# The last tile's PSUM banks and first convolution tap in a streaming-encoder layer

**Profiler page.** How to read it: one execution, slowest core, us unless ns; L and a number is a source line. 1 busy time by engine, 2 the same in 40 slices (tenths; PEclk the granted TensorE clock), 3 DMA queues, 4 the chain that set the end, 5 groups by cost and what they waited for, 6 DMA issues and landing times.

```text
span 3509.8 us, 55782 instructions; the slowest of 8 cores (3481.1 to 3509.8 us)
## 1 busy us (share of the span) xinstructions
PE 3072.5 (88%) x16755; PEld 1332.4 (38%) x16755; DVE 2274.8 (65%) x4129; ACT 2439.5 (70%) x3337; POOL 264.7 (8%) x260
## 2 busy tenths in 40 slices
PE   5896757788999989988998999989998999899778
PEld 2453444433333333333333333333333333333333
DVE  4782268737874687368835883579457945795596
ACT  4454458778778877786878787878797879786411
POOL 0000000000120012000200020002100200021011
PEclk9998878899999999999999999999999999999999
DMA  7889864743425432443343333423342335233442
GB/s 216 176 193 209 226 98 84 145 157 114 115 85 168 126 103 87 153 124 106 94 155 125 109 106 123 151 73 116 128 170 80 116 109 167 57 98 103 142 115 95
DMA packets 463258, 448.87 MB, mean 128 GB/s; under 512 B 30024, under 2 KB 431576, under 8 KB 459864
## 3 DMA queue, kind: packets, MB, share of 16 engines
q1 hardware_dynamic: 439056, 418.95, 39.4%
q0 software_dynamic: 23744, 26.32, 6.1%
q10 hardware_dynamic: 168, 0.04, 0.0%
HBM read 416.95 MB, written 80.74 MB: 142 GB/s over the span
## 4 chain that ended last, share of the span: by engine, by line
PE 65%; ACT 11%; issue 10%; DVE 7%; DMA 6%; SPq 1%; ACTq 0%; DVEq 0%; POOL 0%; POOLq 0%
PE pp L1285 7%; PE pp L1202 7%; PE pp L1015 6%; PE pp L1288 5%; PE pp L1211 5%; PE pp L1298 4%; PE pp L1271 4%; PE pp L1019 4%; PE pp L1024 3%; PE pp L1153 3%; PE pp L1011 3%; PE pp L1161 3%; PE pp L1059 2%; ACT att_mem L1457 2%; ACT att_mem L1449 2%
## 5 line engine op out<-in xcount | busy, mean ns | idle before, releaser
L1442 ACT ACTIVATE att_mem<-pp 128x1024 bf16<-128x1024 f32 (+2 forms) x576 | 549.0, 953 | 435.2 <-PE pp L1271 296.2
L1457 ACT ACTIVATE att_mem<-pp 128x1024 bf16<-128x1024 f32 (+2 forms) x576 | 548.9, 953 | 81.9 <-PE pp L1288 78.0
L1805 DVE TENSOR_TENSOR att_mem<-att_mem 128x1024 bf16<-128x1024 bf16 (+3 forms) x512 | 336.6, 658 | 374.6 <-ACT att_mem L1449 367.6
L1449 ACT ACTIVATE att_mem<-att_mem 128x1024 bf16<-128x1024 bf16 (+2 forms) x576 | 567.0, 984 | 0.4
L2039 POOL TENSOR_TENSOR work<-work 128x512 bf16<-128x512 f32 x176 | 227.8, 1325 | 2571.4 <-ACT work L1549 2524.6
L1202 PE MATMUL pp<-work 128*128 128x512 bf16 x1408 | 366.8, 383 | 22.9 <-DVE work L1979 14.1
L1285 PE MATMUL pp<-att_mem,ntri 128*128 128x512 bf16 (+3 forms) x1152 | 338.9, 377 | 43.1 <-ACT att_mem L1449 40.4
L1015 PE MATMUL pp<-work 128*128 128x512 bf16 x1408 | 364.6, 382 | 0.0
L1969 DVE TENSOR_SCALAR work<-pp,cols 128x512 f32<-128x512 f32 x352 | 285.5, 811 | 102.0 <-PE pp L1015 99.1
L1298 PE MATMUL pp<-att_mem 128*64 128x512 bf16 (+3 forms) x1152 | 228.7, 391 | 107.0 <-ACT att_mem L1457 104.7
L1288 PE MATMUL pp<-att_mem,nones 128*128 128x512 bf16 (+2 forms) x1088 | 315.6, 373 | 0.0
(11 more groups left out here) (261 smaller groups left out, 4521.1 us busy)
## 6 DMA issues: line engine op xcount, KB each, us to landing
work<-up_bf SPq DMA_DIRECT2D x176, 512.0 KB, 5.4
work<-x SPq DMA_DIRECT2D x64, 512.0 KB, 7.9
work<-w_in_bf SPq DMA_DIRECT2D x32, 1024.0 KB, 8.0
work<-down_bf SPq DMA_DIRECT2D x32, 1024.0 KB, 5.2
work<-w_out_bf SPq DMA_DIRECT2D x16, 1024.0 KB, 6.7
work<-xq_bf SPq DMA_DIRECT2D x16, 1024.0 KB, 5.7
work<-xo_bf SPq DMA_DIRECT2D x16, 1024.0 KB, 5.6
out<-work SPq DMA_DIRECT2D x32, 512.0 KB, 3.8
```

The costliest lines, as they stand in the source:

```text
L1442: act.activation(out=e_sb[n % 2][:, :, c0:TT], in_=pz[:, :, c0:TT], func=AF.Exp).then_inc(*up("act_e", n))
L1449: act.activation(out=sp_sb[n % 2][:, :, c0:TT], in_=e_sb[n % 2][:, :, c0:TT], func=AF.Ln, bias=1.0).then_inc(*up("act_sp", n))
L1457: act.activation(out=w_sb[n % 2][:, :, c0:TT], in_=pz[:, :, c0:TT], func=AF.Exp).then_inc(*up("act_w", n))
L1805: dve.tensor_tensor(out=rn[:, :, c1:TT], in0=ro[:, :, c1:TT], in1=s_[:, :, c1:TT], op=ALU.add).then_inc(*up("dve_R", n))
```

**Timings so far.**

| what | value |
|---|---|
| time, three runs | median 3515.45 us (3510.31 to 3892.87) |
| profiled execution | 3511.34 us, span 3509.8 us on the slowest core |
| spans of the eight cores | 3481.1 to 3509.8 us |
| busy over the span | TensorE 88%, VectorE 65%, ScalarE 70%, GpSimd 8% |
| last tile's up taps c1, c2, c3 on VectorE | 44 each, mean 837, 776, 775 ns |
| last tile's halo copies on VectorE | 44, mean 185 ns |

**Computes.**

```python
merged = gate_attn * (o_attn @ w_branch_attn[l]) + gate_ssm * (o_ssm @ w_branch_ssm[l])
x = x + rms_norm(merged @ w_out[l], norm_mix_post[l])
h = rms_norm(x, norm_xa_pre[l])
xa = memory_cross_attention(h, mem_n, xa_wq[l], xa_wk[l], xa_wv[l], xa_wo[l])
x = x + rms_norm(xa, norm_xa_post[l])
h = rms_norm(x, norm_ffn_pre[l])
f = conv_ffn(h, ffn_w_up[l], ffn_conv_w[l], ffn_conv_b[l], ffn_w_down[l])
x = x + rms_norm(f, norm_ffn_post[l])

def conv_ffn(h, w_up, conv_w, conv_b, w_down):
    up = h @ w_up                       # 1024 -> 2 * 2816
    up = causal_depthwise_conv(up, conv_w, width=3) + conv_b
    gate, val = jnp.split(up, 2, axis=-1)
    return (jax.nn.gelu(gate) * val) @ w_down
```

**Change tried.** In the last tile, the fills from the first output-projection fill on rotate over all eight banks. A bank that no dense fill held before waits for the end of the last attention step's output (`dve_oa`). In the same tile, c1 of every up fill is an Identity activation with scale and bias on ScalarE, behind the fill and, as before, behind the product that frees the destination; VectorE's c2 waits for it. The model that lays out the order is told of ScalarE's new unit. Tiles 0 to 6 are as before.

```diff
--- before.py
+++ after.py
@@ -456,7 +456,9 @@
         rest.append(u)
     assert not casts, casts
     P.holder = {}
-    P.banks(rest, [5, 6, 7])
+    wide = rest.index(("fill", "out", NT - 1, 0, 0))
+    P.banks(rest[:wide], [5, 6, 7])
+    P.banks(rest[wide:], [0, 1, 2, 3, 4, 5, 6, 7])
     rest = first[done:] + rest
     first = first[:done]
 
@@ -514,7 +516,7 @@
 ATTENTION = ("av", "qk", "w", "ez", "ln", "ew", "r", "oa")
 SP_LINES = (("kv",), ("oast", "oald"), ("ldw",), ("out", "xld"), ("side",), ("osst",))
 PE_US = {"ga": 1.73, "gs": 1.73, "ba": 0.86, "bs": 0.86, "out": 1.73, "tr": 0.53, "xs": 1.73, "xt": 0.53, "xo": 1.73, "up": 1.73, "dn": 1.73, "V": 1.06, "y": 1.85, "yt": 1.06, "glu": 0.86}
-ACT_US = {"gelu": 0.48, "yc": 0.57, "gt": 0.57, "gx": 0.57, "gl": 0.95, "ge": 0.95, "pl": 0.41, "pn": 1.56, "xx": 0.90, "ge4": 1.75}
+ACT_US = {"c1": 0.57, "gelu": 0.48, "yc": 0.57, "gt": 0.57, "gx": 0.57, "gl": 0.95, "ge": 0.95, "pl": 0.41, "pn": 1.56, "xx": 0.90, "ge4": 1.75}
 DVE_US = {"rot": 1.25, "scan": 1.41, "unr": 1.30, "gy": 0.96, "gm": 1.99, "pq": 1.40, "pr": 1.19, "px": 0.66, "th": 1.13, "xm": 0.90, "xn": 1.41, "xe": 0.60, "c1": 0.72, "c2": 0.66, "c3": 0.72, "ch": 0.09}
 SP_US = {"uld": 2.1, "kv": 1.4, "gains": 1.5, "side": 1.1}
 SP_KB = {"uld": 512, "osst": 512, "ldw": 1024, "gains": 1536, "side": 1536, "oast": 128, "oald": 512, "out": 512, "xld": 512}
@@ -635,7 +637,7 @@
             while win * 3.4133 < t + us:
                 busy[win] = busy.get(win, 0.0) + min(t + us, (win + 1) * 3.4133) - max(t, win * 3.4133)
                 win += 1
-        if e == "act" and us and u[0] != "yc":
+        if e == "act" and us and u[0] not in ("yc", "c1"):
             s = "gelu" if u[0] in GELU_SET else "exp"
             if s != table:
                 table, t = s, t + 1.3
@@ -986,6 +988,9 @@
     def os_name(t):
         return ("osst%d" % (t % 2 if t < NT - 1 else 0), t)
 
+    def behind_attention(key):
+        return [("dve_oa", NT - 1, 3)] if key[0] in ("out", "xs", "xo", "tr", "xt", "up", "dn") and key[1 if key[0] != "tr" else 2] == NT - 1 else []
+
     def bank(*key):
         return ps[bank_of[key]]
 
@@ -1033,7 +1038,7 @@
                     pe.wait_ge(*w)
             else:
                 base = key[:4] if k == "dn" else key
-                for w in need("pe", *freed(prior[base])):
+                for w in need("pe", *(freed(prior[base]) or (behind_attention(base) if prior[base] is None else []))):
                     pe.wait_ge(*w)
                 o = bank(*base)
                 g = group_of(key)
@@ -1541,6 +1546,14 @@
                     x = act.activation(out=Pm[tb % 2][:, 2 * hp + hh, :], in_=bank("xs", t, tb, hp)[:, 256 * hh:256 * hh + 256], func=AF.Exp, scale=SC,
                                        bias=nmx[:, c:c + 1], accum_out=sm[:, c:c + 1])
                 x.then_inc(*up("act_xx", t, tb, hp))
+            elif k == "c1" and a[0] == NT - 1:
+                t, n = a
+                f, v = n // 2, n % 2
+                chunk = f + 22 * v
+                co = cg[(f // 4) % 2][:, f % 4, :] if v == 0 else cv[:, f % 8, :]
+                for w in need("act", ("pe_f", "up", t, f, v), ("pool_am", t, f - 8) if f >= 8 else None):
+                    act.wait_ge(*w)
+                act.activation(out=co, in_=bank("up", t, f, v), func=AF.Identity, scale=convw[:, 2, chunk:chunk + 1], bias=convb[:, chunk:chunk + 1]).then_inc(*up("act_tap", n))
             elif k == "ge4":
                 t, b = a
                 nf = min(4, 22 - 4 * b)
@@ -1963,12 +1976,14 @@
                 chunk = f + 22 * v
                 co = cg[(f // 4) % 2][:, f % 4, :] if v == 0 else cv[:, f % 8, :]
                 src = bank("up", t, f, v)
-                if k == "c1":
+                if k == "c1" and t == NT - 1:
+                    pass
+                elif k == "c1":
                     for w in need("dve", ("pe_f", "up", t, f, v), ("pool_am", t, f - 8) if f >= 8 else None):
                         dve.wait_ge(*w)
                     dve.tensor_scalar(out=co, in0=src, scalar1=convw[:, 2, chunk:chunk + 1], scalar2=convb[:, chunk:chunk + 1], op0=ALU.mult, op1=ALU.add).then_inc(*up("dve_ffn", "c1", t, n))
                 elif k == "c2":
-                    for w in need("dve", ("dve_ffn", "c1", t, n)):
+                    for w in need("dve", ("dve_ffn", "c1", t, n) if t < NT - 1 else ("act_tap", n)):
                         dve.wait_ge(*w)
                     dve.scalar_tensor_tensor(out=co[:, 1:TT], in0=src[:, 0:TT - 1], scalar=convw[:, 1, chunk:chunk + 1], in1=co[:, 1:TT], op0=ALU.mult, op1=ALU.add).then_inc(*up("dve_ffn", "c2", t, n))
                 elif k == "c3":
```

**Forecast.** The prediction took VectorE to bound the last tile's up-projection before and TensorE after the change. Gains of 17 us there, 1 in the last convolution and 2 in the cross-attention sum to 20: 3515 - 20 = 3495 us, range 3482 to 3509.

**Effect.** New time over old: 0.9972, so close to no change.

The changed kernel took 3506.57 us in the median of 16 runs, the kernel before 3514.72 us; the ratio is 0.9972, interval 0.9961 to 0.9983, so about 10 us less (3515 x 0.0028). The forecast was 20 us less. The ratio leaves out the runs of either kernel in which the cores of one die or of both had a lower granted clock and the kernel took up to 11% longer; the medians hold them all.

A forecast was written before the change was run, and what follows sets the result against it.

The forecast's parts named there:

- The cost of a fill on VectorE: Last tile's up-projection: VectorE's 2.09 us per fill loses the 0.72 us first tap, leaving 1.37, perhaps about 1.6.
- The up stage: Last tile's 44 up-projection fills: pace passes from VectorE to TensorE at 1.73 us each, 76 us, 17 us less.
- The feed of weights: Up-projection rival: weights stay below the needed 151 GB/s (121 before), stage stays near 93 us, about 3,520 us; held unlikely.
- The GELUs on ScalarE: Last tile's up-projection: eight banks absorb the roughly 2 us for which a GELU delays a tap.
- Less backlog at the end: Last tile's last convolution: it starts with less backlog, 1 us gained.
- The down-projection: Last tile's down-projection: already TensorE's, so nothing gained.
- The banks in the cross-attention: Last tile's cross-attention: a dependency chain that more banks don't shorten; freeing of banks given 2 us.
- The tap on ScalarE: Last tile's up-projection: 44 taps on ScalarE at an estimated 0.6 us each, 26 us beside its 3.82 per 30.
- The rival with a table loaded again for each change between tap and GELU: Up-projection: ScalarE's table reloads starve VectorE, stage stays at 93 us or slightly more, about 3,520 us; held unlikely.

**Why the prediction was wrong.**

The forecast was 3495 us, 20 less; measured are 0.9972 of the time before, about 10 less. The direction and the bottleneck were right; about half of the gain was given back behind the stage that gave it. The main cause is the place of the GELUs in ScalarE's order, ahead of taps that VectorE waits for: it cost 4.9 us of delay behind the stage (12.1 us against 7.2 with the GELUs two taps later), and the longer idle time of TensorE was followed by a lower clock.

- **The cost of a fill on VectorE.** The step said that one fill costs VectorE 2.09 us before, and that without its first tap 1.37 us are left, perhaps 1.6. Measured: 1.58. Right.
- **The up stage.** The step said that it becomes TensorE's at 1.73 us per fill, 17 us shorter. Measured: 93.4 to 77.9 us, 15.5 shorter, with TensorE busy in 30.00 of 30 us. Right, and 1.5 us short in size. The feed of weights rose from 121 to 151 GB/s and held nothing up.
- **The GELUs on ScalarE.** The step said that eight banks absorb the 2 us for which a GELU delays a tap. This is the step that failed, and the main cause of the lost half. The banks absorb it for TensorE, and so the stage looks finished on time; they absorb nothing for VectorE. In ScalarE's fixed order a GELU of four chunks stands ahead of the taps of the next fills, and it waits for VectorE's last correction of its block. Once VectorE is a little behind, ScalarE sits idle before each GELU (3.1 us at the second, 5.6 at the fifth) with filled banks waiting; then VectorE sits idle for the GELU and the tap behind it, 1.93 us. Eight fills thus cost VectorE 14.64 us against TensorE's 13.82, and with 3.20 us lost at the first GELU, where the table is loaded, the second tap of VectorE's last fill begins 7.0 us after the last up matmul instead of 2.0. The first down matmuls that need the end of the convolution start 12.1 us after the last up fill instead of 6.9. With nothing changed but the place of those GELUs, two taps later, that distance was 7.2 us, the last tile took 202.5 us instead of 208.6, and the ratio to the kernel before was 0.994 (interval 0.9918 to 0.9962). The Trainium skill (PSUM — Partial Sum Buffer, Engine vs sequencer instructions) calls the queues of ScalarE and VectorE strict FIFO; by that rule a ready tap cannot pass a waiting GELU, and the trace agrees: four to six taps ran back to back behind each.
- **Less backlog at the end.** The step gave this 1 us of gain. It was 5.2 us of loss, for the same reason. It was worked out from the time of one fill, without adding up what each block of eight leaves behind.
- **The down-projection.** The step said that nothing changes there. It got 2.1 us longer (34.7 to 36.8). TensorE idled 8.7 us ahead of it instead of 2.8, and in the 9 us behind the gap the granted clock was 0.72, a mix of the 1.2 and the 2.4 GHz level, where it was 1.00 before.
- **The banks in the cross-attention.** The step gave them 2 us. In the changed kernel it was 0.8. With the eight banks alone the kernel took 0.9999 of the time before (0.9973 to 1.0026), with 1.7 us less in the cross-attention and 2.9 more in the down-projection behind a longer gap. With the tap alone, on three banks, it took 0.9988 (0.997 to 1.0006), 4.9 us less in the last tile; with both the last tile is 8.7 us shorter, and with the banks alone it was 2.0 us longer, so here the banks are worth having only once the tap is off VectorE.
- **The tap on ScalarE.** The estimate was 0.6 us each. One is 0.78 us long, and in a row each costs 0.66 us from start to start (four in 2.77 us). Beside the GELUs ScalarE is still busy for only 15.9 of 30 us, so this decided nothing. The rival with a table loaded again for each change between tap and GELU did not come: one load of 1.28 us in the whole stage. The Trainium skill (ScalarE: Activation LUTs, Table sets: the hidden batching unit) says that identity comes with every set, and the trace agrees.

The sum of what happened in the last tile: -15.5 for the up stage, +5.2 for VectorE's lag, +2.1 for the down-projection at a lower clock, -0.8 and -0.3 for the rest, -9.3 by stretches and -8.7 as the median of the whole. Against the forecast of -20 that is 1.5 us less from the up stage, 6.2 from VectorE's lag (+5.2 where -1 stood), 2.1 from the down-projection and 1.2 from the cross-attention; the end gave 0.3 more.

VectorE's pace was tested too. Its third tap now waits directly for the second, which takes time; with the third tap put behind the next fill's second, a fill cost 1.38 instead of 1.58 us, but the wait behind each GELU grew from 1.93 to 2.77 us and the down matmuls that need the end of the convolution started 13.3 us after the last up fill, not earlier than the 12.1. So the pace was not the cause.

**What to carry to other kernels.**

When a step of a pipeline moves to another engine, look at what already stands in that engine's fixed order: a unit that waits for the consumer, put ahead of units that the consumer waits for, costs a round trip each time (1.93 us here), even if the engine is half idle. Compare the period of a whole block on each engine and not that of one unit, and carry the backlog to the end of the stage; buffers hid it here from the producer only, and the work behind the stage then waits for all of it. An idle gap of TensorE can cost more than its own length: here the stretch behind 8.7 us of idling took 2.1 us longer, at a lower clock.

**What the runs showed of the hardware.**

- The low clock after a gap came at shorter gaps than I had expected. TensorE's idle time before the first down matmuls that need the end of the convolution, and the time from there to the end of the last down fill: 2.8 us idle, 34.7 us (one core 36.2) in the kernel before; 2.7 us idle with the tap on ScalarE and three banks, 34.7 us on four cores and 36.4 on four; 3.7 us idle with the GELUs two taps later, 36.4 us on all eight; 8.7 us idle with the change, 36.1 to 37.5; 9.9 us idle with the third tap behind the next fill's second, 36.7 to 37.2; 13.5 us idle with the banks alone, 37.3 to 37.6. Why cores of one run part at the same gap was not settled.
- Up to the last tile, cores with the same program and equal amounts of data drift apart by 40 us (3256 to 3296 at its first output-projection fill) and then, in the changed kernel, run it within 5 us of each other (206.9 to 211.7). A change in a tail is better read from each core's own start of the tail than from the slowest core's span.
- Taking a PSUM bank of 512 float32 columns through a scale and bias took ScalarE 0.78 us, and 0.66 us from start to start in a row (four in 2.77 us). On VectorE the same step took 0.84 us, and 0.72 us from start to start. So in a row ScalarE was the faster of the two.
